# The sparse branch's values once per head, as two halves of 64 queries, with three banks for scores and one for turned probabilities, in a hybrid decoder block

## The chip, the cores and the metric

The kernel runs on one core of a Trainium2 chip, in one launch. The metric is the device time in microseconds (us). TensorE (PE, with its weight loads, PEld), VectorE (DVE), ScalarE (ACT), GpSimd (POOL) and SyncE (SP) each have a queue of their own, worked off in order, and wait for one another by semaphores. SBUF holds the operands, PSUM (eight banks of 128 partitions and 512 f32 columns) what TensorE writes.

## The reference

One decoder layer over 512 tokens of width 1024: an input projection, four heads of differential attention (the difference of two softmaxes) and eight heads of sparse attention beside it (three branches, mixed by gates), an output projection, and a gated feed-forward layer. Cut to what the change touches:

```python
h = rms_norm(x, norm1[l])
proj = h @ w_in[l]
# sparse group, 8 heads of 64 over 2 key/value groups; o_cmp from 31 compressed keys
sc = einsum('bgqcd,bgckld->bgqckl', q_c, kg) * scale + bias       # slc: all 8 blocks are selected, so
p = softmax(where(dist >= 0, sc, NEG))                            # this branch sees every earlier key
o_slc = einsum('bgqckl,bgckld->bgqcd', p, vg)
o_win = ...   # the same form with k_w, v_w and a window of 512
o = gates[..., 0:1] * o_cmp + gates[..., 1:2] * o_slc + gates[..., 2:3] * o_win
x = x + concatenate([o_diff, rms_norm(o, nsa_norm[l])], -1) @ w_out[l]
x = x + (silu(h2 @ w_gate) * (h2 @ w_up)) @ w_down                # h2 = rms_norm(x, norm2[l])
```

## The kernel before

**Tiles.** The 512 tokens are four tiles of 128 queries. Attention is cut into 100 slots, `(kind, head, branch, i)`: `nsa` for a sparse head, branch b (0 selected, 1 window) and tile i of queries; `diff` for a head of the differential group, its two maps b = 0 and 1; `cmp` for the compressed branch. Tile i sees i + 1 blocks of 128 keys. `plan_slots` lays the four tiles of a sparse head and branch one after another, and between such groups the two slots of a differential tile.

**A slot's way.** TensorE makes the scores (L961, L962; L950 for `cmp`), VectorE adds the bias and takes the extremum (L1676), ScalarE the exponential into E (L1283). TensorE transposes each block of 128 x 128 probabilities (`turn_probs`, L977) into a bank, ScalarE copies that to PT (`copy_turned`, L1295), TensorE multiplies PT, as the stationary operand of 128 columns, with the values of 64 columns (`values`, L1001), and VectorE scales the result and adds it up in `mix` (`gather`, L1726, L1729). A slot of `diff` goes the same way with 128 columns of values, its first map is not transposed, and ScalarE gathers it (L1305).

**Banks.** Two for projections, two for scores (`SCORE[s % 2]`), two for transposed probabilities (`TURN[n % 2]`), two for outputs (`OUTP[n % 2]`), where n counts the slots that are transposed, 84 in all.

**Order.** TensorE's steps are written out; in step s stand, in this order, the transposes of slot s - 3, the scores of slot s, as many pieces of the projections as `STEP_PIECES[s]` says (a table of 0 to 9 per step; a piece is 3 to 6 matmuls), and the values of slot s - 4. ScalarE's step has the copy of slot s - 3, the high parts of a projection, the exponential of slot s, the gathering of a `diff` slot, and then the casts `w_hi<-raw` of weights whose place came free (L1202). What the transposes and scores wait for:

```python
if n >= 2:
    pe.wait_ge(s_pt, n - 1)        # turn_probs: the copy before the last one
elif s >= 2:
    pe.wait_ge(s_exp, s - 1)       # scores: the exponential of slot s - 2
```

After the slots (about 43 to 275 us) follow the output projection and the feed-forward layer (L821 to L823, L840 to L842, L1159 to L1161), in which weights come in as sums made by DMA. A matrix product in f32 is two passes of weight load and matmul in the profile; those in fp32r are one. All matmuls of the slots use the whole array. Narrower tiles of it stand in one small job, `hc`, with 64 weight columns (L923) and 32 (L926), both with 64 moving columns.

## Time and profile before

| | |
|---|---|
| time, median of 3 runs | 651.25 us (651.13 to 651.65) |
| the profiled execution: time | 652.01 us |
| the profiled execution: span | 650.2 us |
| granted TensorE clock, mean | 0.999 |
| TensorE busy | 638.5 us, 98% |
| VectorE, ScalarE, GpSimd busy | 452.8, 354.5, 245.5 us |

The span runs from the first to the last instruction; what the execution took beyond it lies around them. A group's line gives its source line, engine, operation, output and inputs, and how often it ran. A matmul's duration has its passage through the array in it, so neighbours overlap: what one costs is the distance from its start to the next one's.

### The profile page before, as it was taken

What the parts mean: (1) busy time and instruction counts of PE and PEld (TensorE: products, weight loads), DVE (VectorE), ACT (ScalarE), POOL (GpSimd) and SP (SyncE); (2) the same over time, 40 slices, a digit from 0 to 9 for tenths busy, and PEclk for the clock granted to TensorE, in tenths of its full rate; (3) what the DMA queues carried; (4) which work ended last, traced back from release to release, by engine and by line L of the source; (5) the groups of instructions that cost most, each with busy time, mean ns of one, the idle gap of its engine ahead of it and who ended that gap; (6) DMA issues with size and microseconds to landing.
All of it is one profiled execution on the core that took longest, in us unless ns stands there. A gap on an engine that the chain in (4) does not pass through costs nothing.

```text
span 650.2 us, 11350 instructions
## 1 busy us (share of the span) xinstructions
PE 638.5 (98%) x4029; PEld 571.1 (88%) x4029; DVE 452.8 (70%) x957; ACT 354.5 (55%) x697; POOL 245.5 (38%) x152
## 2 busy tenths in 40 slices
PE   8999999999999999999999999999999999999996
PEld 7888998988899887888888899999999998888884
DVE  5435437655656887634279898888988898788984
ACT  7646435879565568625332464444454456655653
POOL 4766344575161542453302103435353320121521
PEclk9999999999999999999999999999999999999999
DMA  8979979479997998997399957878777668989813
GB/s 245 274 177 232 256 201 230 109 196 329 278 233 174 228 203 217 188 229 206 111 305 283 257 162 245 256 231 253 219 241 216 198 219 318 318 243 257 291 64 129
DMA packets 116007, 146.58 MB, mean 225 GB/s; under 512 B 5252, under 2 KB 73968, under 8 KB 115952
## 3 DMA queue, kind: packets, MB, share of 16 engines
q1 hardware_dynamic: 96936, 110.49, 53.9%
q0 software_dynamic: 16352, 30.84, 27.2%
q10 hardware_dynamic: 2664, 4.53, 2.0%
q8 instruction: 33, 0.54, 0.3%
q14 instruction: 22, 0.18, 0.1%
HBM read 139.53 MB, written 59.00 MB: 305 GB/s over the span
## 4 chain that ended last, share of the span: by engine, by line
PE 95%; DVE 2%; DMA 1%; issue 1%; POOL 1%; ACT 0%; DVEq 0%; ACTq 0%; POOLq 0%
PE bank L821 10%; PE bank L823 10%; PE bank L822 10%; PE bank L1161 8%; PE bank L1159 8%; PE bank L1160 8%; PE bank L840 7%; PE bank L842 7%; PE bank L841 7%; PE bank L1001 6%; PE bank L977 3%; PE bank L961 3%; PE bank L962 2%; PE bank L1040 1%; DMA rows<-in_cmp_pos_v_dram 1%
## 5 line engine op out<-in xcount | busy, mean ns | idle before, releaser
L766 POOL TENSOR_TENSOR w_lo<-raw,w_hi 128x1024 fp32r<-128x1024 f32 (+1 forms) x63 | 156.9, 2493 | 225.6 <-ACT w_hi L1202 224.7
L1202 ACT CAST w_hi<-raw 128x1024 fp32r<-128x1024 f32 (+2 forms) x123 | 127.1, 1039 | 123.2 <-PE bank L1161 44.9
L1676 DVE CUSTOM_DVE_ANT_0 bank<-bank,bias 128x128 f32<-128x128 f32 (+3 forms) x96 | 47.6, 497 | 75.8 <-PE bank L962 40.0
L1833 DVE TENSOR_TENSOR w_lo<-raw,w_hi 128x1024 fp32r<-128x1024 f32 (+1 forms) x61 | 72.9, 1195 | 12.9 <-ACT w_hi L1202 12.9
L840 PE MATMUL bank<-xT_hi,w_hi 128*128 128x512 f32 x200 | 79.9, 399 | 0.0
L842 PE MATMUL bank<-xT_hi,w_lo 128*128 128x512 f32 x200 | 78.7, 394 | 0.0
L841 PE MATMUL bank<-xT_lo,w_hi 128*128 128x512 f32 x200 | 78.6, 393 | 0.0
L1159 PE MATMUL bank<-xs,w_hi 128*128 128x256 f32 x256 | 72.3, 282 | 0.0
L1161 PE MATMUL bank<-xs,w_lo 128*128 128x256 f32 x256 | 72.2, 282 | 0.0
L1160 PE MATMUL bank<-xs,w_hi 128*128 128x256 f32 x256 | 72.2, 282 | 0.0
L787 POOL DMA_DIRECT2D down_sums<-in_w_down_dram x21 | 23.3, 1111 | 109.6 <-DMA down_sums<-in_w_down_dram 54.9
L1283 ACT ACTIVATE E<-bank,nmax 128x128 f32<-128x128 f32 (+3 forms) x80 | 42.5, 531 | 29.1 <-DVE nmax L1676 28.2
L1295 ACT COPY PT<-bank 128x384 f32<-128x384 f32 (+3 forms) x84 | 35.4, 421 | 26.7 <-PE bank L977 26.7
L1161 PEld LDWEIGHTS bank<-xs,w_lo 128*128 128x128 f32 x256 | 48.7, 190 | 0.0
L1159 PEld LDWEIGHTS bank<-xs,w_hi 128*128 128x128 f32 x256 | 48.6, 190 | 0.0
L1160 PEld LDWEIGHTS bank<-xs,w_hi 128*128 128x128 f32 x256 | 48.6, 190 | 0.0
L1001 PEld LDWEIGHTS bank<-v_nsa,PT 128*128 128x128 f32 x320 | 43.4, 191 | 5.8 <-issue 2.5
L842 PEld LDWEIGHTS bank<-xT_hi,w_lo 128*128 128x128 f32 x200 | 37.6, 188 | 8.6
L1001 PE MATMUL bank<-v_nsa,PT 128*128 128x64 f32 x320 | 43.4, 266 | 1.6 <-issue 0.9
L840 PEld LDWEIGHTS bank<-xT_hi,w_hi 128*128 128x128 f32 x200 | 37.7, 188 | 6.9
L841 PEld LDWEIGHTS bank<-xT_lo,w_hi 128*128 128x128 f32 x200 | 37.7, 189 | 6.8
L823 PE MATMUL bank<-w_hi,form_lo_a 128*128 128x512 f32 x98 | 38.4, 392 | 0.0
(287 smaller groups left out, 1703.8 us busy)
## 6 DMA issues: line engine op xcount, KB each, us to landing
raw<-mixed_sums SPq DMA_DIRECT2D x32, 512.0 KB, 4.8
raw<-in_w_gate_dram SPq DMA_DIRECT2D x22, 512.0 KB, 4.8
raw<-in_w_in_dram SPq DMA_DIRECT2D x20, 512.0 KB, 5.5
down_sums<-in_w_down_dram POOLq DMA_DIRECT2D x17, 512.0 KB, 8.7
mixed_sums<-in_w_up_dram SPq DMA_DIRECT2D x16, 512.0 KB, 10.8
mixed_sums<-in_w_gate_dram SPq DMA_DIRECT2D x16, 512.0 KB, 9.1
mixed_sums<-mixed_sums POOLq DMA_DIRECT2D x16, 512.0 KB, 12.6
raw<-in_w_up_dram SPq DMA_DIRECT2D x14, 512.0 KB, 4.8
```

The costliest lines, as they stand in the source:

```text
L766: nc.gpsimd.tensor_tensor(wv_lo(k)[:, 0:n], raw_at(k)[:, 0:n], wv_hi(k)[:, 0:n].bitcast(F32), ALU.subtract).then_inc(s_split, 1)
L821: nc.tensor.matmul(o, a_hi, b_hi, start=first, stop=False)
L823: return nc.tensor.matmul(o, a_lo, b_hi, start=False, stop=last)
L840: nc.tensor.matmul(bank[:, :], hi, xT_hi[:, kt, :], start=kt == 0, stop=False)
L841: nc.tensor.matmul(bank[:, :], hi, xT_lo[:, kt, :], start=False, stop=False)
L842: return nc.tensor.matmul(bank[:, :], lo, xT_hi[:, kt, :], start=False, stop=kt == KT - 1)
L1001: mm = nc.tensor.matmul(bank[:, 0:v.shape[1]], PT[:, n % 2, j * P:(j + 1) * P], v, start=j == 0, stop=j == i)
L1159: nc.tensor.matmul(o, wv_hi(k)[:, w], x_hi(a)[:, kt, :], start=kt == 0, stop=False)
L1160: nc.tensor.matmul(o, wv_hi(k)[:, w], x_lo(a)[:, kt, :], start=False, stop=False)
L1161: mm = nc.tensor.matmul(o, wv_lo(k)[:, w], x_hi(a)[:, kt, :], start=False, stop=kt == 3)
L1202: nc.scalar.copy(wv_hi(k)[:, 0:n], raw_at(k)[:, 0:n]).then_inc(s_whi, 1)
L1833: nc.vector.tensor_tensor(wv_lo(k)[:, 0:n], raw_at(k)[:, 0:n], wv_hi(k)[:, 0:n].bitcast(F32), ALU.subtract).then_inc(s_dlo, 1)
```

## The change

It has five parts.

1. `values` no longer runs once per slot of the sparse branch but once per unit. A unit is the four slots of a head and branch, except for the last such group, whose four slots stay units of their own, as do the slots of `diff` and `cmp`. So 15 groups of four become 15 units; the values of all four tiles stand where those of the fourth stood, and those of the first three are gone from their steps.
2. In such a unit each block of 128 queries is multiplied as two halves of 64, the first to partitions 0 to 63 of the output bank, the second to 64 to 127, so that each uses a tile of 128 rows and 64 columns of the array; the four query tiles lie side by side in the bank. 150 matmuls become 300.
3. `SCORE` has three banks, `TURN` one: transposes wait for the last copy, scores for the exponential of slot s - 3. Outputs alternate over two banks by units.
4. The copied probabilities of a unit all have to stay, so they lie in PT (1024 columns) and sq (512), by `place_of_probs`; a copy waits for the unit whose values read its place (`held_by`). `gather` works off a unit's four tiles at once.
5. Of head 3 of the differential group the keys are projected before the queries. A memset of sq is gone, and the products for lambda go to `lam_in`.

`STEP_PIECES` and the order within a step are as before.

```diff
-             ("dq", 3), ("dk", 3), ("mt", 4), ("mt", 6), ("mt", 5)]
+             ("dk", 3), ("dq", 3), ("mt", 4), ("mt", 6), ("mt", 5)]
...
-    of_upto = [sum(1 for x_ in turned[:n + 1] if slots[x_][0] != "diff") for n in range(len(turned))]
-    od_upto = [n + 1 - of_upto[n] for n in range(len(turned))]
+    last_group = [s for s in range(last_nsa - NT + 1, last_nsa + 1)]
+    units = []
+    for s in turned:
+        if slots[s][0] != "nsa" or s in last_group:
+            units.append((s,))
+        elif slots[s][3] == NT - 1:
+            units.append(tuple(range(s - NT + 1, s + 1)))
+    unit_at = {u[-1]: n for n, u in enumerate(units)}
+    unit_of = {s: n for n, u in enumerate(units) for s in u}
+    of_upto = [sum(1 for u in units[:n + 1] if slots[u[0]][0] != "diff") for n in range(len(units))]
+    od_upto = [n + 1 - of_upto[n] for n in range(len(units))]
+    def place_of_probs(s):
+
+        kind, h, b, i = slots[s]
+        if kind == "cmp":
+            return 0, 6 * P, 2 * P
+        if kind == "diff":
+            return (0, 0, (i + 1) * P) if s > last_nsa and i % 2 == 0 else (1, 0, (i + 1) * P)
+        if i == NT - 1:
+            return 1, 0, NT * P
+        first = 6 * P if i == 0 and s < last_free and (s // NT) % 2 else (0, P, 3 * P)[i]
+        return 0, first, (i + 1) * P
+
+    def held_by(s):
+
+        which, lo, n = place_of_probs(s)
+        mine = [unit_of[x_] for x_ in range(s) if x_ in turn and place_of_probs(x_)[0] == which
+                and place_of_probs(x_)[1] < lo + n and lo < sum(place_of_probs(x_)[1:])]
+        return max(mine, default=None)
...
-        PROJ, SCORE, TURN, OUTP = ps[0:2], ps[2:4], ps[4:6], ps[6:8]
+        PROJ, SCORE, TURN, OUTP = ps[0:2], ps[2:5], ps[5], ps[6:8]
...
-            PT = sb("PT", [P, 2, 512], F32, attention)
+            PT = sb("PT", [P, 1024], F32, attention)
...
+        def probs(s):
+
+            which, lo, n = place_of_probs(s)
+            return (PT, sq)[which][:, lo:lo + n]
...
-                bank = SCORE[s % 2]
+                bank = SCORE[s % 3]
                 pe.wait_ge(s_evac, needed(slots[s], ("q", "k", "dq", "dk", "hc")))
                 if kind == "diff":
                     pe.wait_ge(s_dup[h], 32)
-                if s >= 2 and slots[s - 2][0] == "diff" and slots[s - 2][2] == 1:
-                    pe.wait_ge(s_comb, sum(1 for z in slots[:s - 1] if z[0] == "diff" and z[2] == 1))
-                elif s >= 2:
-                    pe.wait_ge(s_exp, s - 1)
+                if s >= 3 and slots[s - 3][0] == "diff" and slots[s - 3][2] == 1:
+                    pe.wait_ge(s_comb, sum(1 for z in slots[:s - 2] if z[0] == "diff" and z[2] == 1))
+                elif s >= 3:
+                    pe.wait_ge(s_exp, s - 2)
...
-                if n >= 2:
-                    pe.wait_ge(s_pt, n - 1)
+                if n >= 1:
+                    pe.wait_ge(s_pt, n)
                 for j in range(2 if kind == "cmp" else i + 1):
-                    mm = nc.tensor.transpose(TURN[n % 2][:, j * P:(j + 1) * P], E[:, s % E_SLOTS, j * P:(j + 1) * P],
+                    mm = nc.tensor.transpose(TURN[:, j * P:(j + 1) * P], E[:, s % E_SLOTS, j * P:(j + 1) * P],
                                              ident[:, :])
                 mm.then_inc(s_turn, 1)
...
             def values(s):
-                if s not in turn:
+                if s not in unit_at:
                     return
-                kind, h, b, i = slots[s]
-                n = turn[s]
+                n = unit_at[s]
+                kind, h, b, _ = slots[s]
                 bank = OUTP[n % 2]
                 pe.wait_ge(s_evac, needed(slots[s], ("dv",)))
-                pe.wait_ge(s_pt, n + 1)
-                if n >= 2 and slots[turned[n - 2]][0] == "diff":
+                pe.wait_ge(s_pt, turn[s] + 1)
+                if n >= 2 and slots[units[n - 2][0]][0] == "diff":
                     pe.wait_ge(s_odf, od_upto[n - 2])
                 elif n >= 2:
                     pe.wait_ge(s_of, of_upto[n - 2])
+                g = h // HEADS_PER_GROUP
                 if kind == "cmp":
                     for g in range(GROUPS):
-                        mm = nc.tensor.matmul(bank[:, g * 256:(g + 1) * 256], PT[:, n % 2, g * P:(g + 1) * P],
+                        mm = nc.tensor.matmul(bank[:, g * 256:(g + 1) * 256], probs(s)[:, g * P:(g + 1) * P],
                                               vc_bd[:, g, :], start=True, stop=True)
+                elif len(units[n]) > 1:
+
+                    for s_ in units[n]:
+                        i = slots[s_][3]
+                        for j in range(i + 1):
+                            v = v_nsa[:, b, j, g * HD:(g + 1) * HD]
+                            for half in (0, HD):
+                                mm = nc.tensor.matmul(bank[half:half + HD, i * HD:(i + 1) * HD],
+                                                      probs(s_)[:, j * P + half:j * P + half + HD], v,
+                                                      start=j == 0, stop=j == i)
                 else:
-                    g = h // HEADS_PER_GROUP
+                    i = slots[s][3]
                     for j in range(i + 1):
                         v = v_nsa[:, b, j, g * HD:(g + 1) * HD] if kind == "nsa" else v_diff[:, j, h * P:(h + 1) * P]
-                        mm = nc.tensor.matmul(bank[:, 0:v.shape[1]], PT[:, n % 2, j * P:(j + 1) * P], v,
+                        mm = nc.tensor.matmul(bank[:, 0:v.shape[1]], probs(s)[:, j * P:(j + 1) * P], v,
                                               start=j == 0, stop=j == i)
                 mm.then_inc(s_pv, 1)
...
-                if n >= 2:
-                    act.wait_ge(s_pv, n - 1)
-                nc.scalar.copy(PT[:, n % 2, 0:w], TURN[n % 2][:, 0:w]).then_inc(s_pt, 1)
+                if held_by(s) is not None:
+                    act.wait_ge(s_pv, held_by(s) + 1)
+                nc.scalar.copy(probs(s), TURN[:, 0:w]).then_inc(s_pt, 1)
...
-                    m = mix[:, i, 512 + h * HD:512 + (h + 1) * HD]
-                    if b == 0 and h < late_head:
-                        nc.vector.tensor_scalar(m, bank[:, 0:HD], coef[:, s:s + 1], None, ALU.mult).then_inc(s_of, 1)
-                    else:
+                    if b or h >= late_head:
                         dve.wait_ge(s_of, of_upto[n] - 1)
-                        nc.vector.scalar_tensor_tensor(out=m, in0=bank[:, 0:HD], scalar=coef[:, s:s + 1], in1=m,
-                                                       op0=ALU.mult, op1=ALU.add).then_inc(s_of, 1)
+                    for s_ in units[n]:
+                        i = slots[s_][3]
+                        m = mix[:, i, 512 + h * HD:512 + (h + 1) * HD]
+                        z = bank[:, i * HD:(i + 1) * HD] if len(units[n]) > 1 else bank[:, 0:HD]
+                        if b == 0 and h < late_head:
+                            ins = nc.vector.tensor_scalar(m, z, coef[:, s_:s_ + 1], None, ALU.mult)
+                        else:
+                            ins = nc.vector.scalar_tensor_tensor(out=m, in0=z, scalar=coef[:, s_:s_ + 1], in1=m,
+                                                                 op0=ALU.mult, op1=ALU.add)
+                    ins.then_inc(s_of, 1)
...
-            nc.vector.memset(vc_bd[:, :, :], 0.0)
-            link(nc.vector.memset(sq[:, :], 0.0))
+            link(nc.vector.memset(vc_bd[:, :, :], 0.0))
```

Two places show the order before and now. The first is TensorE's queue in the steps 69 to 71, where the four tiles of head 6, branch 0, have been scored and no pieces of projections stand between. `E` are probabilities, `PT` and `sq` turned ones, `v_nsa` values, `vc_bd` and `kc_s` belong to the compressed branch. Before:

```order
L1001 MATMUL bank<-v_nsa,PT 128x64
L977 MATMUL bank<-ident,E 128x128 x3
L961 MATMUL bank<-k_diff,q_diff 128x128
L962 MATMUL bank<-k_diff,q_diff 128x128
L1001 MATMUL bank<-v_nsa,PT 128x64 x2
L977 MATMUL bank<-ident,E 128x128 x4
L961 MATMUL bank<-k_diff,q_diff 128x128
L962 MATMUL bank<-k_diff,q_diff 128x128
L1001 MATMUL bank<-v_nsa,PT 128x64 x3
L977 MATMUL bank<-ident,E 128x128 x2
L950 MATMUL bank<-kc_s,q_nsa 128x2x32 x8
```

Now:

```order
L1010 MATMUL bank<-ident,E 128x128 x3
L994 MATMUL bank<-k_diff,q_diff 128x128
L995 MATMUL bank<-k_diff,q_diff 128x128
L1010 MATMUL bank<-ident,E 128x128 x4
L994 MATMUL bank<-k_diff,q_diff 128x128
L995 MATMUL bank<-k_diff,q_diff 128x128
L1010 MATMUL bank<-ident,E 128x128 x2
L983 MATMUL bank<-kc_s,q_nsa 128x2x32 x8
```

The values of one, two and three blocks are gone from between the transposes. They stand, with those of the fourth tile, behind the pieces of step 71:

```order
L873 MATMUL bank<-xT_hi,w_hi 128x512
L874 MATMUL bank<-xT_lo,w_hi 128x512
L875 MATMUL bank<-xT_hi,w_lo 128x512
L1038 MATMUL bank<-v_nsa,PT 64x64 x12
L1038 MATMUL bank<-v_nsa,sq 64x64 x8
L994 MATMUL bank<-k_nsa,q_nsa 128x128
L995 MATMUL bank<-k_nsa,q_nsa 128x128
```

So 20 matmuls of 64 x 64 stand in a row, where 1, 2, 3 and 4 of 128 x 64 stood in four steps.

The second place is VectorE's queue while it works on the bias of heads 0 and 1, between the first and the second making of coefficients (`coef`). The gathers are those to `mix`. Before:

```order
L1676 ISA bank,nmax<-bank,bias 128x256
L1676 ISA nmax 128x1
L1726 TENSOR_SCALAR mix<-bank,coef 128x64
L1638 TENSOR_TENSOR k_diff<-bank,k_diff 64x512
L1676 ISA bank,nmax<-bank,bias 128x384
L1676 ISA nmax 128x1
L1726 TENSOR_SCALAR mix<-bank,coef 128x64
L1638 TENSOR_TENSOR k_diff<-bank,k_diff 64x512
L1676 ISA bank,nmax<-bank,bias 128x512
L1676 ISA nmax 128x1
L1726 TENSOR_SCALAR mix<-bank,coef 128x64
L1676 ISA bank,nmax<-bank,bias 128x128
```

Now:

```order
L1720 ISA bank,nmax<-bank,bias 128x256
L1720 ISA nmax 128x1
L1682 TENSOR_TENSOR k_diff<-bank,k_diff 64x512
L1720 ISA bank,nmax<-bank,bias 128x384
L1720 ISA nmax 128x1
L1682 TENSOR_TENSOR k_diff<-bank,k_diff 64x512
L1720 ISA bank,nmax<-bank,bias 128x512
L1720 ISA nmax 128x1
L1720 ISA bank,nmax<-bank,bias 128x128
L1720 ISA nmax 128x1
L1775 TENSOR_SCALAR mix<-bank,coef 128x64 x4
L1742 RECIPROCAL ssum<-ssum 128x4
```

Four gathers follow the bias of the first slot of the group after the next; before, one stood after the bias of each slot.

## Rows read from the trace of the kernel before

**Rows 1.** The page of the profiled execution: span, busy time of TensorE, chain that ended last.

```profile
span 650.2 us, 11350 instructions
...
PE 638.5 (98%) x4029; PEld 571.1 (88%) x4029; DVE 452.8 (70%) x957; ACT 354.5 (55%) x697; POOL 245.5 (38%) x152
...
PE 95%; DVE 2%; DMA 1%; issue 1%; POOL 1%; ACT 0%; DVEq 0%; ACTq 0%; POOLq 0%
```

**Rows 2.** Busy time by stretch: us, engine busy (instructions), PEclk, DMA share, GB/s.

```profile
225.00:250.00 25.00, 23.99 (x159) 20.67 (x159) 21.39 (x82) 17.66 (x52) 10.11 (x8) 1.00 0.97 195
...
300.00:400.00 100.00, 100.00 (x547) 86.23 (x546) 73.46 (x105) 45.12 (x61) 23.24 (x16) 1.00 0.78 214
```

**Rows 3.** One line, L1001: the sparse branch's values; durations ns min/median/max, first and last start.

```profile
L1001 PEld LDWEIGHTS bank<-v_nsa,PT x320: 186/192/192, 51.7 to 250.1; 128*128 128x128 f32 x160
L1001 PE MATMUL bank<-v_nsa,PT x320: 217/275/323, 51.9 to 250.2; 128*128 128x64 f32 x160
```

**Rows 4.** Timeline of TensorE's matmuls from 206.5 us: start us, us, engine, line.

```profile
206.70 0.33 PE L1001 MATMUL bank<-v_nsa,PT 128*128 128x64 f32 x2
206.87 0.50 PE L977 MATMUL bank<-ident,E 128*128 128x128 f32 x3
207.12 0.31 PE L961 MATMUL bank<-k_diff,q_diff 128*128 128x128 f32 x1
...
207.38 0.60 PE L1001 MATMUL bank<-v_nsa,PT 128*128 128x64 f32 x4
207.82 0.61 PE L977 MATMUL bank<-ident,E 128*128 128x128 f32 x4
208.18 0.30 PE L961 MATMUL bank<-k_diff,q_diff 128*128 128x128 f32 x1
...
208.44 0.83 PE L1001 MATMUL bank<-v_nsa,PT 128*128 128x64 f32 x6
209.10 0.39 PE L977 MATMUL bank<-ident,E 128*128 128x128 f32 x2
```

**Rows 5.** Timeline of weight loads (PEld), 162.5 to 165 us, narrow tiles.

```profile
163.26 0.31 PEld L923 LDWEIGHTS bank<-mix,w 128*64 128x64 f32 x4 [0.48 <-DVE mix L1603]
163.63 0.47 PEld L926 LDWEIGHTS bank<-w,mix 128*32 128x32 f32 x8
164.20 0.19 PEld L840 LDWEIGHTS bank<-xT_hi,w_hi 128*128 128x128 f32 x1
164.31 0.19 PEld L841 LDWEIGHTS bank<-xT_lo,w_hi 128*128 128x128 f32 x1
```

**Rows 6.** Timeline of the matmuls (PE) of the same stretch.

```profile
163.29 0.42 PE L923 MATMUL bank<-mix,w 128*64 128x64 f32 x4
163.64 0.63 PE L926 MATMUL bank<-w,mix 128*32 128x64 f32 x8
```

**Rows 7.** Timeline of ScalarE, 206.5 to 211.5 us.

```profile
207.40 0.48 ACT L1295 COPY PT<-bank 128x384 f32<-128x384 f32 x1 [0.42 <-PE bank L977]
...
207.97 0.37 ACT L1283 ACTIVATE E<-bank,nmax 128x128 f32<-128x128 f32 x1
...
208.33 1.98 ACT L1202 CAST w_hi<-raw 128x1024 fp32r<-128x1024 f32 x2
210.21 0.59 ACT L1295 COPY PT<-bank 128x512 f32<-128x512 f32 x1
```

**Rows 8.** Timeline of ScalarE, 70 to 77 us.

```profile
74.62 1.05 ACT L1202 CAST w_hi<-raw 128x1024 fp32r<-128x1024 f32 x1 [3.65 <-DMA raw<-in_w_in_dram]
75.57 0.36 ACT L1295 COPY PT<-bank 128x256 f32<-128x256 f32 x1
```

**Rows 9.** Timeline of TensorE, 73 to 74 us.

```profile
73.46 0.50 PE L977 MATMUL bank<-ident,E 128*128 128x128 f32 x3
```

**Rows 10.** Timeline of ScalarE, 244 to 247 us.

```profile
245.46 0.51 ACT L1295 COPY PT<-bank 128x384 f32<-128x384 f32 x1
```

**Rows 11.** Timeline of TensorE, 244 to 247 us.

```profile
245.61 0.61 PE L977 MATMUL bank<-ident,E 128*128 128x128 f32 x4
```

More of the change, by code:

```diff
@@ L288, in hymba_block @@
     last_diff_qk = {h: max(i for i, x_ in enumerate(slots) if x_[:2] == ("diff", h)) for h in range(DIFF_HEADS)}
+    last_free = min(i for i, x_ in enumerate(slots) if x_[0] == "diff")
     cmp_slot = [i for i, x_ in enumerate(slots) if x_[0] == "cmp"]
@@ L1660, in add_bias @@
                 kind, h, b, i = slots[s]
-                bank = SCORE[s % 2]
+                bank = SCORE[s % 3]
                 dve.wait_ge(s_qk, s + 1)
```

27 lines of the change are left out of this document (14 added, 13 removed).

## The prediction

> **What bounds the kernel now.** I read the page first. TensorE is busy for 98% of a span of 650.2 us, and it makes 95% of the chain that ended last [rows 1]. A busy share of a pipelined engine can hide pauses, so I went on to the stretches: even at its loosest, from 225 to 250 us, TensorE is busy for 23.99 of 25 us, and from 300 us on for all of it; ScalarE and VectorE stand far below, and the granted clock is 1.00, the 2.4 GHz level [rows 2]. So nearly each microsecond that leaves or enters TensorE's queue leaves or enters the time. The values of the sparse branch stand there as 320 pairs of weight load and matmul (each f32 matmul of the code is two of them) between 51.7 and 250.2 us [rows 3]; all that changes lies in that stretch. The profiled execution took 652.0 us, the median of the runs is 651.25 us, 0.8 less. The sum is made against 652.0 and then lowered by 0.8.
>
> **Part 1, the values of 15 of the 16 heads-and-branches.** What they cost now is the time from their first matmul to the transposes that follow: 0.17 us for one block of keys (206.70 to 206.87), 0.44 for two (207.38 to 207.82), 0.66 for three (208.44 to 209.10) [rows 4]; for four I estimate 0.88, a third more than for three. That is 2.15 us per head, at 0.11 us a pass. A pass streams only 64 columns there; what it waits for is its load of 128 weight columns, as the narrow tiles show: four passes with 64 weight columns load within 0.31 us, eight with 32 within 0.47 [rows 5], and their matmuls, with the same 64 moving columns, take 0.42 and 0.63 us, so four passes more cost 0.21, or 0.053 each [rows 6]. A pass with half the weight columns is thus worth 0.053 to 0.06; I take 0.055.
>
> The change makes 20 small matmuls, 40 passes, out of 10 matmuls, 20 passes. One after another they would take 40 x 0.055 = 2.2 us, which is no gain. The gain hangs on the two halves, which stand on different columns of the array, running at once: 1.1 us. No row shows two halves at once, so the bounds are 1.1 and 2.2. I take 1.1, since the two write separate halves of a bank's partitions and nothing in one needs the other.
>
> To this comes the change of tile shape, once in and once out. The eight narrow matmuls end at 164.27; the last began some 0.22 earlier (the shortest duration of such a matmul is 217 ns), at 164.05, and streams for 0.05. The load of L840 starts at 164.20 and the load behind it at 164.31 [rows 3, 5, 6]. So there is a hole of 0.10 before the load, and 0.21 before anything streams. Without a change of shape, loads lie under the matmul ahead. I take 0.15 for each way, 0.3 a head, with bounds of 0 and 0.42.
>
> So 1.4 us a head take the place of 2.15: **-0.75 x 15 = -11.2 us**, with bounds of -15.8 (no cost of changing shape) and +5.2 (halves one after another, 2.5 a head; +7.4 with the dearest change of shape).
>
> On the first term, the Trainium skill (TensorE: Matmul & The Clock Gate, Part 3) says that matmuls on separate column tiles run concurrently, and gives 2.38x for three tiles with 512 moving columns; scaled to two tiles, 1.6x, 40 passes would take 1.4 us and the term would be an estimated -6.7 us. No row here shows it. On the second, it says (TensorEngine Tiling (Array Packing), Key Properties) that a change of tiling mode drains TensorE. The trace agrees only in part: the load at 164.20 starts before the last narrow matmul has ended at 164.27 [rows 5, 6]; a full drain would add 0.07 each way, 2 us in all.
>
> **Part 2, one bank for the turned probabilities.** This is what costs. Transposes for slot n+1 open a step of TensorE, and now they wait until ScalarE has copied slot n out of the only bank. Behind that wait stand, in TensorE's queue, the scores of the step, its pieces of projection, and all else. Until now they waited for the copy before the last. So wherever the trace shows a copy ending after the next transposes had begun, TensorE would have stood.
>
> The place at 206.87 shows how. These transposes are copied from 207.40 to 207.88; the next start at 207.82, and those after at 209.10, while their bank's copy ends at 210.80, 1.70 us late, since ScalarE has exponentials and two casts of weights (1.98 us) ahead of it [rows 4, 7]. Between the two, TensorE now does 0.44 and 0.66 us of values, which the change takes from there and puts after the last slot. So TensorE would stand for 2.8 us where the first term credited 1.1 as saved.
>
> I took all 83 pairs of a copy (L1295) and the next transposes (L977) from the timeline. In 22 the copy ends later, from the largest, 2.47 us (75.93 against 73.46) [rows 8, 9], to the last, 0.36 (245.97 against 245.61) [rows 10, 11]; the sum is 17.4 us. A pause also moves the transposes behind it, so of neighbours only the largest counts. That leaves twelve places: 2.47, 0.63, 1.23, 2.31, 1.67, 0.07, 0.11, 1.70, 0.23, 1.04, 0.75 and 1.04, together 13.2 us. At seven of them values leave the steps just ahead of the wait (three times 0.17, once 0.44, three times 1.1: +4.3 us), a thirteenth becomes late by that (+0.4), and at four a full set of values comes to stand there, 0.55 more than now (-2.2 us). 13.2 + 4.3 + 0.4 - 2.2 = 15.7, so **+16 us**. The bounds: if ScalarE used each pause to get ahead, so that later ones shrink, some 6 us; if each late copy counted, 17.4 + 2.5 = 20.
>
> **Part 3, what costs nothing.** A third bank for scores lets them wait for the exponentials of three slots earlier in place of two; it can give back what TensorE idles from 225 to 250 us, 1.0 us at most [rows 2], and nothing where the transposes, which stand ahead of the scores, already wait. Outputs are gathered by VectorE four at once; the number is the same, and VectorE is under 21.4 of 25 us at its busiest here [rows 2]. If that cover went, four gathers in a row would make one score's bias late by about a microsecond, once a head. The probabilities now lie in two tiles; a copy waits for the values that read its place, which have been issued a step earlier. The keys of head 3 are made before the queries, and their doubling DMA stands one place earlier in POOL's queue; nobody waits there.
>
> **Sum.** 652.0 - 11.2 + 16 = 656.8 us, and 656.0 as a median. Its own range, with halves at once, is 651 to 661.
>
> **The rivals.**
> *The pauses are small* (the other side). ScalarE's lag comes from casts and table work that it could do while TensorE stands; at 74.62 it had stood 3.65 us for a load from DRAM [rows 8], and such a wait need not come again once TensorE is later. Then pauses come to 6 us and the time to 652.0 - 11.2 + 6 - 0.8 = 646.0. It decides from the point where pauses sum to less than 11.2 us. Against it: at 207.40 ScalarE was waiting for TensorE's own transposes, so the lag there starts anew and moves along with any pause [rows 7].
> *The halves take turns.* If the loads of the two tiles share one path, part 1 is +5.2 and the time 652.0 + 5.2 + 16 - 0.8 = 672.4 us. For it: in this kernel a pass with few moving columns is bound by its load. Against: it would need two tiles with separate columns to exclude each other.
> *No change*: pauses that eat just what the halves gain; it is the edge between the first two.
>
> **How the numbers follow.** The sum as forecast 0.47, small pauses 0.28, turns 0.20, no change 0.05. About 0.2% (1.3 us) is what a measurement can tell from nothing. Faster holds the small pauses and a sliver of the forecast's lower end, 0.31; within 0.2% 0.06; slower 0.63. The range takes in small pauses with 2 us below them and the turns: 644 to 672.
>
> **What the profile after would show.** Part 1 right: 40 narrow passes within 1.1 to 1.4 us, loads of the two halves overlapping; wrong: 0.055 from one pass to the next. Part 2 right: TensorE idle ahead of transposes until a copy of ScalarE ends, a dozen times, 16 us in all, and busy for some 5% less of 50 to 250 us; wrong if it idles there under 11 us. Right or wrong, nothing should change after 275 us but the start. The forecast falls above all if ScalarE's copies follow the transposes at once.

## The result and the profile after

The changed kernel takes 661.34 us (median of four runs, 660.22 to 669.89), the kernel before 651.23 us beside it (651.13 to 651.65). The ratio over the runs (not that of the medians, 1.0155) is 1.0183, with an interval of 1.0097 to 1.0268. By the medians it is slower by 10.1 us, where 4.8 were forecast; that lies in the stated range of 644 to 672 and 0.3 above the forecast's own, 651 to 661. The profiled execution is the one of 669.89 us; the other three lie between 660.2 and 662.0, and most of the difference has a cause of its own, shown below.

First the page of the changed kernel. It answers to [rows 1].

```profile
span 668.1 us, 11856 instructions
...
PE 637.0 (95%) x4329; PEld 561.0 (84%) x4329; DVE 452.4 (68%) x956; ACT 356.0 (53%) x697; POOL 244.3 (37%) x152
...
PEclk9999799999999879999999999999999999999999
...
PE 84%; DMA 5%; ACT 4%; DVE 3%; issue 3%; POOL 2%; SPq 0%; DVEq 0%; ACTq 0%
...
L1010 PE MATMUL bank<-ident,E 128*128 128x128 f32 x208 | 38.8, 285 | 20.1 <-ACT PT L1339 11.4
```

TensorE falls from 98% to 95% of the span, and from 95% to 84% of the chain that ended last. The rest of the chain has gone to ScalarE and to the transfers and VectorE work that ScalarE waits for. The row of L1010 says where: 20.1 us of idle time ahead of the transposes, most of it ended by a copy of ScalarE (L1339).

The waits of TensorE in the same kernel (line, what it waited for, us in total, times, longest):

```profile
PE bank L1010 <- ACT PT L1339: 11.4, 13, 3.9
PE bank L1010 <- ACT sq L1339: 8.5, 5, 2.7
```

Together 19.9 us in 18 waits. No row of this view has scores (L994) waiting; in the kernel before they waited three times:

```profile
PE bank L961 <- DVE E L1711: 1.5, 3, 0.9
```

By stretch, with the windows of [rows 2] and those around them:

```profile
43.00:100.00 57.00, 52.69 (x397) 45.86 (x396) 22.89 (x86) 27.46 (x68) 27.52 (x20) 0.94 0.87 212
...
225.00:250.00 25.00, 21.87 (x140) 18.27 (x141) 16.75 (x69) 9.93 (x30) 8.67 (x8) 0.86 1.05 209
...
300.00:400.00 100.00, 100.00 (x479) 83.03 (x478) 63.04 (x92) 42.06 (x63) 24.25 (x15) 1.00 0.82 212
```

From 300 us on TensorE is as busy as before, at the same clock. Before that, two columns have changed: TensorE's busy time, and PEclk, the granted clock, which stood at 1.00 in every row of [rows 2] and now falls to 0.94 and 0.86. Narrower windows show that this is not a small fall over a long time; in three places the clock is at its lower level, 1.2 GHz:

```profile
76.00:83.00 7.00, 6.17 (x29) 6.20 (x30) 1.86 (x5) 3.39 (x10) 3.44 (x2) 0.51 1.01 294
...
219.40:222.80 3.40, 3.40 (x39) 2.54 (x39) 2.01 (x7) 0.38 (x1) 3.40 (x4) 0.50 0.89 289
236.50:243.30 6.80, 5.90 (x19) 4.84 (x19) 3.80 (x10) 2.65 (x7) 2.35 (x1) 0.50 1.10 229
```

The first begins inside a pause of 3.9 us that ends at 76.8, the second 1.7 us behind a pause of 2.1, the third inside a pause of 2.7 that ends at 237.4. A matmul of L873 with 512 moving columns starts 0.42 to 0.43 us before the next one there, in place of 0.23. So work at half clock takes twice as long, and the 17 us lose 8.5 us at most; TensorE is busy for 15.5 of them.

**The values.** The timeline of TensorE at a unit of four slots (start, us, engine, line):

```profile
59.76 0.39 PE L875 MATMUL bank<-xT_hi,w_lo 128*128 128x512 f32 x1
60.07 0.92 PE L1038 MATMUL bank<-v_nsa,PT 128*64 128x64 f32 x24
60.82 0.64 PE L1038 MATMUL bank<-v_nsa,sq 128*64 128x64 f32 x16
61.39 0.44 PE L1010 MATMUL bank<-ident,E 128*128 128x128 f32 x2
```

L875 begins at 59.76 and streams for 0.23 (the distance of its neighbours), to 59.99; 1.40 us later the transposes begin. Forecast were 1.4 us a head. What this saves against the kernel before is another question, taken up behind the experiments. The 40 passes begin in pairs, the two halves of a pair some 6 ns apart and the pairs every 58 ns, so the halves do run at once. The Trainium skill (TensorE: Matmul & The Clock Gate, Part 3) says that matmuls on separate column tiles run concurrently; the trace agrees, and more fully than the 1.6 times that had been scaled from it: one after another at 58 ns, 40 passes would take 2.3 us, and they take 1.2.

**The wait.** The place of [rows 4, 7] stands in the changed kernel at 213.6 us. TensorE:

```profile
213.61 0.49 PE L1010 MATMUL bank<-ident,E 128*128 128x128 f32 x3
...
214.76 0.63 PE L1010 MATMUL bank<-ident,E 128*128 128x128 f32 x4 [0.49 <-ACT PT L1339]
...
217.67 0.41 PE L1010 MATMUL bank<-ident,E 128*128 128x128 f32 x2 [2.11 <-ACT sq L1339]
```

and ScalarE:

```profile
214.14 0.48 ACT L1339 COPY PT<-bank 128x384 f32<-128x384 f32 x1 [0.24 <-PE bank L1010]
...
214.71 0.37 ACT L1327 ACTIVATE E<-bank,nmax 128x128 f32<-128x128 f32 x1
...
215.06 1.98 ACT L1246 CAST w_hi<-raw 128x1024 fp32r<-128x1024 f32 x2
216.94 0.58 ACT L1339 COPY sq<-bank 128x512 f32<-128x512 f32 x1
```

An exponential and two casts still stand ahead of the copy, which ends at 217.52; the transposes that need the only bank begin at 217.67. The two pauses, 0.49 and 2.11, make 2.6 us; 2.8 were forecast for this place.

### The profile page after: what moved, and what is told of

It is laid out like the page before. It is cut to its first block, busy times and chain, and to the rows that moved or that the text cites. A ratio compares the mean times of both kernels' runs of the same rounds, so it can differ in the third digit from the quotient of the medians.

```text
span 668.1 us, 11856 instructions
## 1 busy us (share of the span) xinstructions
PE 637.0 (95%) x4329; PEld 561.0 (84%) x4329; DVE 452.4 (68%) x956; ACT 356.0 (53%) x697; POOL 244.3 (37%) x152
## 4 chain that ended last, share of the span: by engine, by line
PE 84%; DMA 5%; ACT 4%; DVE 3%; issue 3%; POOL 2%; SPq 0%; DVEq 0%; ACTq 0%
PE bank L854 9%; PE bank L856 9%; PE bank L855 9%; PE bank L1205 8%; PE bank L1203 8%; PE bank L1204 8%; PE bank L873 6%; PE bank L875 5%; PE bank L874 5%; DMA raw<-in_w_in_dram 3%; PE bank L1010 3%; PE bank L1038 2%; PE bank L994 1%; PE bank L995 1%; PE bank L1045 1%
## 5 line engine op out<-in xcount | busy, mean ns | idle before, releaser
L799 POOL TENSOR_TENSOR w_lo<-raw,w_hi 128x1024 fp32r<-128x1024 f32 (+1 forms) x63 | 155.1, 2465 | 248.0 <-ACT w_hi L1246 247.2
L1882 DVE TENSOR_TENSOR w_lo<-raw,w_hi 128x1024 fp32r<-128x1024 f32 (+1 forms) x61 | 74.8, 1226 | 24.1 <-ACT w_hi L1246 24.0
L873 PE MATMUL bank<-xT_hi,w_hi 128*128 128x512 f32 x200 | 80.9, 404 | 0.0
L875 PE MATMUL bank<-xT_hi,w_lo 128*128 128x512 f32 x200 | 79.7, 398 | 0.0
L1010 PE MATMUL bank<-ident,E 128*128 128x128 f32 x208 | 38.8, 285 | 20.1 <-ACT PT L1339 11.4
L1010 PEld LDWEIGHTS bank<-ident,E 128*128 128x128 f32 x208 | 24.9, 144 | 29.2 <-issue 23.3
L875 PEld LDWEIGHTS bank<-xT_hi,w_lo 128*128 128x128 f32 x200 | 38.1, 191 | 8.8
L873 PEld LDWEIGHTS bank<-xT_hi,w_hi 128*128 128x128 f32 x200 | 38.1, 190 | 7.0
L1205 PE MATMUL bank<-xa,w_lo 128*128 128x256 f32 x128 | 36.1, 282 | 0.0
## 6 DMA issues: line engine op xcount, KB each, us to landing
mixed_sums<-mixed_sums POOLq DMA_DIRECT2D x16, 512.0 KB, 13.6
```

The lines of the kernel that those rows point to most:

```text
L799: nc.gpsimd.tensor_tensor(wv_lo(k)[:, 0:n], raw_at(k)[:, 0:n], wv_hi(k)[:, 0:n].bitcast(F32), ALU.subtract).then_inc(s_split, 1)
L873: nc.tensor.matmul(bank[:, :], hi, xT_hi[:, kt, :], start=kt == 0, stop=False)
L875: return nc.tensor.matmul(bank[:, :], lo, xT_hi[:, kt, :], start=False, stop=kt == KT - 1)
L1010: mm = nc.tensor.transpose(TURN[:, j * P:(j + 1) * P], E[:, s % E_SLOTS, j * P:(j + 1) * P], ident[:, :])
L1205: mm = nc.tensor.matmul(o, wv_lo(k)[:, w], x_hi(a)[:, kt, :], start=False, stop=kt == 3)
L1882: nc.vector.tensor_tensor(wv_lo(k)[:, 0:n], raw_at(k)[:, 0:n], wv_hi(k)[:, 0:n].bitcast(F32), ALU.subtract).then_inc(s_dlo, 1)
```

## Experiments

All edits are against the changed kernel, if nothing else is said. e1 to e4, e5 to e8 and e9 to e12 are three groups, each with its own runs of the kernel before on the same chip (651.27, 650.96 and 651.24 us); ratios are to those. A difference between two groups, and one to the changed kernel, goes across chips. The experiments leave no work out. "Pauses" are TensorE's waits ahead of transposes and scores in the profiled execution, "at half clock" is how long the clock was at 1.2 GHz between 43 and 300 us there.

| run | median us | lowest, highest | ratio, 95% interval | pauses us | at half clock us |
|---|---|---|---|---|---|
| the kernel before | 651.23 | 651.13, 651.65 | 1 | 1.5 | 0 |
| the changed kernel | 661.34 | 660.22, 669.89 | 1.0183, 1.0097 to 1.0268 | 19.9 | 17.0 |
| e1, two banks each, units kept | 648.86 | 647.09, 652.84 | 0.9970, 0.9952 to 0.9987 | 9.2 | 6.8 |
| e2, banks alone | 664.82 | 661.45, 667.75 | 1.0205, 1.0165 to 1.0244 | 9.2 | 13.7 |
| e3, whole blocks | 683.08 | 678.73, 685.11 | 1.0465, 1.0419 to 1.0510 | 15.0 | 37.5 |
| e4, scores first | 654.35 | 653.39, 655.19 | 1.0045, 1.0029 to 1.0061 | 10.8 | 6.8 |
| e5, e1 and e4 | 649.00 | 648.40, 651.58 | 0.9967, 0.9950 to 0.9985 | 7.7 | 3.4 |
| e6, fourteen steps of e1 retuned | 652.20 | 649.90, 656.70 | 1.0019, 0.9998 to 1.0041 | 9.7 | 6.9 |
| e7, halves in each slot | 654.77 | 653.94, 657.41 | 1.0049, 1.0021 to 1.0078 | 2.9 | 0 |
| e8, e1 with halves in turn | 662.99 | 661.00, 664.05 | 1.0173, 1.0143 to 1.0202 | 6.8 | 3.4 |
| e9, e1 with four pieces moved | 645.80 | 645.58, 646.04 | 0.9915, 0.9902 to 0.9928 | 5.5 | 0 |
| e10, order of the jobs back | 664.60 | 663.43, 664.70 | 1.0200, 1.0186 to 1.0213 | 16.0 | 13.6 |
| e11, e1 with whole blocks | 662.31 | 658.00, 663.94 | 1.0143, 1.0116 to 1.0169 | 6.7 | 13.7 |
| e12, e5 with four pieces moved | 645.66 | 645.14, 650.16 | 0.9932, 0.9907 to 0.9957 | 5.6 | 0 |

(In e6 two waits ahead of projections, 5.3 us, are counted with the pauses.)

**e1: the banks undone, the units and halves kept.**

```diff
-        PROJ, SCORE, TURN, OUTP = ps[0:2], ps[2:5], ps[5], ps[6:8]
+        PROJ, SCORE, TURN, OUTP = ps[0:2], ps[2:4], ps[4:6], ps[6:8]
...
-                if n >= 1:
-                    pe.wait_ge(s_pt, n)
+                if n >= 2:
+                    pe.wait_ge(s_pt, n - 1)
```

> The changed kernel with the banks of before: two for scores, two for turned probabilities; units and halves stay. Theory (the halves gain 11 us, the one bank costs some 20 us of pauses and part of the clock): the pauses ahead of transposes go, granted clock back to 0.999, 641 to 644 us, TensorE's idle time ahead of transposes under 3 us. Rival A (values collected once per head leave steps too light, whatever the banks): the pauses stay, ahead of scores or transposes, 652 us or more. Rival B (the halves or their change of tile shape cost what they gain): about 651 us with no pauses.

Measured: 648.86 us, 12.5 less than the changed kernel, and the first version that is faster than the kernel before. The waits of its profile:

```profile
PE bank L994 <- DVE E L1755: 4.2, 5, 1.2
PE bank L1010 <- ACT PT L1339: 1.9, 1, 1.9
PE bank L983 <- ACT E L1327: 1.7, 1, 1.7
PE bank L994 <- ACT E L1327: 1.4, 2, 0.9
```

The waits for ScalarE's copies are down to one of 1.9 us, and that one has a cause of its own: in this profile, the slowest of ten runs, the weights for a cast came late.

```profile
74.79 1.04 ACT L1246 CAST w_hi<-raw 128x1024 fp32r<-128x1024 f32 x1 [5.09 <-DMA raw<-in_w_in_dram]
...
76.25 0.63 PE L1010 MATMUL bank<-ident,E 128*128 128x128 f32 x4 [1.85 <-ACT PT L1339]
```

But 7.3 us now stand ahead of scores, where the kernel before had 1.5: steps that gave their values away are too short for the exponential or the combination of two slots earlier (e9 puts this to the test). So the single bank is the cause of the loss; this run and e2 show it from both sides. The expected 641 to 644 us and clock of 0.999 were missed (5 to 8 us, and 0.993 to 0.998), as was the time of each rival. But rival A has part of its mechanism right: light steps cost pauses, whatever the banks.

**e2: the kernel before with the banks of the change**, three for scores and one for turned probabilities, and nothing else (the diff is that of e1 the other way round).

> The kernel before with nothing changed but the banks: three for scores, one for turned probabilities. Theory: the late copies of the trace of before turn into pauses of 13 to 17 us, and the clock falls in the longest; 664 to 670 us. Rival A (light steps are the cause): values still stand in every step, so 652 to 655 us. Rival B says the same as theory here.

Measured: 664.82 us, 13.6 more than the kernel before, with 9.2 us in 11 waits of L977 for the copy L1295. The banks alone cost it. The time is the expected one but the pauses are not (13 to 17 us were): the clock, 13.7 us at its lower level, made up for them. No run has three banks for scores and two for turned probabilities, as eight banks do not suffice for it; all that the third can have given back here is the 1.5 us of waits ahead of scores.

**e3: units, one bank, but whole blocks of 128 queries.**

```diff
-                            for half in (0, HD):
-                                mm = nc.tensor.matmul(bank[half:half + HD, i * HD:(i + 1) * HD],
-                                                      probs(s_)[:, j * P + half:j * P + half + HD], v,
-                                                      start=j == 0, stop=j == i)
+                            mm = nc.tensor.matmul(bank[:, i * HD:(i + 1) * HD],
+                                                  probs(s_)[:, j * P:(j + 1) * P], v,
+                                                  start=j == 0, stop=j == i)
```

> The changed kernel without halves: per unit 10 matmuls of 128 x 64 in a row in place of 20 of 64 x 64. Theory: a unit costs 20 x 0.11 = 2.2 us in place of 1.3 to 1.4, so 15 x 0.8 = 12 us more, of which pauses behind the unit may take back up to 4: 669 to 673 us. Rival B (halves gain nothing net): 661 us or less.

Measured: 683.08 us, 10 above the expected range. Losing the halves costs 21.7 us, 11 more than the values themselves explain (10.6 us, by e11). The pauses are 15.0 us, but the clock was at its lower level in five stretches, 37.5 us in all. The longest:

```profile
222.30:236.00 13.70, 13.68 (x51) 12.27 (x52) 5.84 (x25) 2.52 (x10) 7.90 (x7) 0.50 0.87 220
```

Within that stretch TensorE is busy all the time; the low clock outlasts the pause ahead of it. Half of it, 18.8 us, is 10.3 more than the 8.5 of the changed kernel's profile; with 10.6 for the values and 4.9 less of pauses that makes 16.0, and the spans of the two profiles differ by 15.1.

**e4: scores of slot s ahead of the transposes of slot s-3** in a step of TensorE.

```diff
-                if 3 <= s < n_slots + 3:
-                    turn_probs(s - 3)
                 if s < n_slots:
                     scores(s)
+                if 3 <= s < n_slots + 3:
+                    turn_probs(s - 3)
```

> The changed kernel with the scores of a step ahead of its transposes. Theory: where transposes wait for the one bank, the scores (0.25 to 0.46 us) now lie in the pause, at some 18 places, and what ScalarE waits for comes earlier; 653 to 657 us. If the pauses were set by ScalarE's lag alone and not by the wait at the head of a step, no change: 661 us. Rival A: 659 to 661 us.

Measured: 654.35 us. With one bank still, work that doesn't need it stands ahead of the wait: pauses fall to 10.8 us, half-clock time to 6.8, and 7 of the 10 us are back.

**e5: e1 and e4 together.**

> The kernel with two banks each for scores and turned probabilities (e1) and the scores of a step ahead of its transposes. In e1 what is left of the pauses stands ahead of scores, which wait for the exponential or the combination of slot s - 2. Theory: with scores first, the transposes are held up behind them as well, so nothing is gained: 648 to 652 us. Rival (what ScalarE and VectorE get earlier is worth more, as in e4): 645 us or less.

Measured: 649.00 us, as expected and no different from e1 (648.86). With two banks the transposes have little to wait for, and their place matters little.

**e6: e1, with pieces of projection moved into the steps that idle**, at fourteen steps of the table STEP_PIECES.

```diff
-               4, 2, 1, 0, 3, 2, 9, 1, 2, 1, 1, 2, 2, 1, 0, 3, 2, 0, 1, 0, 0, 2, 3, 1, 2, 0, 1, 1,
-               3, 1, 3, 3, 1, 1, 2, 0, 2, 3, 1, 0, 3, 0, 0, 2, 0, 0, 2, 1, 3, 0, 0, 3, 2, 1, 0, 0,
-               2, 0, 0, 1, 0, 1, 1, 0, 4, 0, 2, 1, 4, 0, 4, 0, 2, 1, 4)
+               4, 2, 1, 0, 3, 2, 9, 1, 2, 1, 1, 2, 3, 0, 0, 3, 1, 1, 1, 0, 0, 2, 3, 1, 3, 0, 0, 1,
+               3, 1, 3, 3, 1, 1, 2, 0, 3, 2, 1, 0, 3, 0, 1, 1, 0, 0, 2, 1, 3, 0, 1, 2, 2, 1, 0, 0,
+               1, 0, 1, 1, 0, 1, 1, 0, 4, 0, 2, 1, 4, 0, 4, 0, 2, 1, 4)
```

> e1 with eight pieces of the projections shifted by one to three steps into steps that lost their values (into steps 40, 45, 52, 64, 70, 78, 86, out of 41, 44, 54, 65, 71, 79, 84). Theory (the rest of the gain is eaten by light steps, and by the clock that falls after long pauses): pauses ahead of scores from 8 to 4 us, no fall of the clock near 225 us, 643 to 646 us. Rival (the pauses are ScalarE's and VectorE's total work, and only change place): 648 to 650 us.

Measured: 652.20 us, worse than e1 and outside what theory and rival had said. The waits show why:

```profile
PE bank L914 <- DVE q_diff L1677: 3.1, 1, 3.1
PE bank L956 <- DVE mix L1647: 2.2, 1, 2.2
PE bank L994 <- DVE E L1755: 1.9, 4, 1.0
PE bank L994 <- ACT E L1327: 1.5, 3, 0.9
```

The pauses ahead of scores fell to 4.4 us. But two jobs (L914 and L956) came forward to a place where VectorE had not made their input, and the clock fell for 3.4 us at each.

**e7: the kernel before, with halves in each slot's own step.**

```diff
+                            for half in (0, HD):
+                                mm = nc.tensor.matmul(bank[half:half + HD, 0:HD],
+                                                      PT[:, n % 2, j * P + half:j * P + half + HD], v,
+                                                      start=j == 0, stop=j == i)
```

> The kernel before with nothing but the halves: each slot of the sparse branch multiplies its blocks as two halves of 64 queries, in its own step, banks as before. Theory: 40 passes at 0.029 us and four times a change of tile shape, in and out, at 0.25 to 0.3 us, make 2.2 to 2.4 us per head in place of 2.15: 651 to 655 us. If a change of shape cost a full drain each way (0.4 us and more), 658 us or more; if it cost nothing, 637 us.

Measured: 654.77 us, 3.8 slower than before: the halves save here as well, but each slot pays the change of tile shape.

```profile
209.10 0.28 PE L823 MATMUL bank<-w_hi,xT_lo 128*128 128x256 f32 x1
209.31 0.34 PE L1003 MATMUL bank<-v_nsa,PT 128*64 128x64 f32 x4
209.58 0.55 PE L977 MATMUL bank<-ident,E 128*128 128x128 f32 x3
```

L823 streams for 0.12 (the distance of its neighbours), to 209.22; the halves begin at 209.31 and the transposes at 209.58. One block of keys takes 0.36 us in place of 0.17, and the transposes behind it another 0.05 more. Two and three blocks lose a little or nothing, and only four gain. What a whole head pays is the distance between its fourth values and the next head's, where TensorE waits for nothing: 87.35 to 100.45 in this run, and in the kernel before

```profile
86.62 1.00 PE L1001 MATMUL bank<-v_nsa,PT 128*128 128x64 f32 x8
...
99.41 1.00 PE L1001 MATMUL bank<-v_nsa,PT 128*128 128x64 f32 x8
```

That is 13.10 us in place of 12.79; over five such heads the mean is 0.30 more, 4.9 us in 16 heads. All waits of TensorE between 43 and 300 us are 3.3 in place of 3.6 us, which leaves 4.6, against 3.8 measured. This is what collecting is for: two changes of shape for ten blocks in place of eight.

**e8: e1, with all first halves of a unit ahead of all second halves.**

```diff
-                    for s_ in units[n]:
-                        for j in range(i + 1):
-                            for half in (0, HD):
+                    for half in (0, HD):
+                        for s_ in units[n]:
+                            for j in range(i + 1):
```

> e1 with all first halves of a unit ahead of all second halves; the same 20 matmuls. Theory (halves overlap only where they alternate): 40 passes at 0.055 us, 1.1 us more per unit, 16 us in all, of which pauses behind them give back some 3: 660 to 665 us. If TensorE finds the overlap by itself, 649 us.

Measured: 662.99 us, 14.1 more than e1, with the same matmuls and no more pauses. A unit takes 2.3 us (59.63 to 61.92) in place of 1.3, which is 14.7 us in 15 units. The halves run at once only where they stand next to each other in TensorE's queue. The timeline has both cases:

```profile
59.63 0.91 PE L1038 MATMUL bank<-v_nsa,PT 128*64 128x64 f32 x12
60.38 0.46 PE L1038 MATMUL bank<-v_nsa,sq 128*64 128x64 f32 x5
...
60.72 0.22 PE L1038 MATMUL bank<-v_nsa,PT 128*64 128x64 f32 x1
60.73 0.22 PE L1038 MATMUL bank<-v_nsa,sq 128*64 128x64 f32 x1
```

Twelve passes of one half take 0.75 us; where the last of the first halves (operand sq) meet the first of the second (PT), pairs start within 10 ns.

**e9: e1, with four of the moves of e6** (steps 52, 64, 70 and 78 get a piece from 54, 65, 71 and 79).

> The changed kernel with two banks for scores and two for turned probabilities, and four moves of one piece of projection each, into the steps 52, 64, 70 and 78 from 54, 65, 71 and 79. Theory (what is left of TensorE's pauses there comes from steps that lost their values and are now too light for the exponentials): pauses ahead of scores fall from 7 us to 4 or less, none comes up ahead of a projection, one fall of the clock at most in this stretch, and the time is 645 to 648 us. Rival (moves only shift pauses, as six of the moves before did): pauses stay at 7 us and the time at 649 or more.

Measured: 645.80 us, ratio 0.9915: faster than both kernels, by 5.4 us than the one before. Its waits and its row from 225 to 250 us:

```profile
PE bank L994 <- DVE E L1755: 3.4, 5, 1.2
...
PE bank L994 <- ACT E L1327: 1.1, 2, 0.9
PE bank L983 <- ACT E L1327: 1.0, 1, 1.0
...
225.00:250.00 25.00, 22.17 (x172) 18.45 (x171) 19.78 (x77) 18.99 (x56) 9.72 (x8) 1.00 1.07 258
```

Pauses are at 5.5 us, over the 4 expected, but the granted clock is 1.00 in all windows. The spans of the two profiles, e1 and e9, differ by 7.2 (651.0 and 643.8), and not all of it comes from the moves: the late weights at 74.79 in e1 hold 2.3 us of its pauses and one of its two falls of the clock, 1.7. The rest is the moves': 1.4 us of pauses and 1.7 of the clock, 3.1 together, as much as the medians differ.

**e10: the keys of head 3 made after its queries again.**

```diff
-             ("dk", 3), ("dq", 3), ("mt", 4), ("mt", 6), ("mt", 5)]
+             ("dq", 3), ("dk", 3), ("mt", 4), ("mt", 6), ("mt", 5)]
```

> The changed kernel with the queries of head 3 made before its keys again, as in the kernel before. Theory (the order of these two jobs costs and gives nothing): 659 to 663 us, within 2 us of the changed kernel, with the same pauses ahead of the transposes (18 to 21 us in the profile). Rival (the doubling of the keys is what some of the pauses hang on): a pause ahead of the scores of head 3 of a microsecond or more, and the time away from the changed kernel's by 3 us or more.

Measured: 664.60 us. That is 3.3 above the changed kernel's median, outside the theory's range. The pauses ahead of transposes are the changed kernel's, place by place (2.1 us in place of 2.1, 2.7 for 2.7, 1.8 for 1.8), and the rival's pause at the scores of head 3 isn't there; only the one of 3.9 us is missing. What differs in time is the clock: 0.989 to 0.991 over the whole run, against 0.994 to 0.996 in the undisturbed runs of the changed kernel, which is 3.3 us of 660. Behind the same pause the clock fell for 6.8 us here and 3.4 there. Whether the order of the jobs has a part in that is open: the two kernels were not timed side by side.

This profile also explains most of the 669.89 us. In the changed kernel's profiled execution ScalarE stands for a transfer of weights from DRAM:

```profile
75.37 1.04 ACT L1246 CAST w_hi<-raw 128x1024 fp32r<-128x1024 f32 x1 [5.15 <-DMA raw<-in_w_in_dram]
76.32 0.36 ACT L1339 COPY PT<-bank 128x256 f32<-128x256 f32 x1
```

and in e10 the same cast:

```profile
70.29 1.05 ACT L1246 CAST w_hi<-raw 128x1024 fp32r<-128x1024 f32 x1 [0.19 <-DMA raw<-in_w_in_dram]
```

In the kernel before, a wait of 3.65 us at this cast [rows 8] was followed by no wait of the transposes, and in e1, also with two banks, one of 5.09 by 1.9 us. With one bank a wait of 5.15 makes 3.9 us of pause, and 6.8 at half clock behind it, 7.3 of the 9.2 us by which this execution lies above the next ones. When the weights come in time, none of it is there. Why they come late in some executions is open; the order of the two jobs does not decide it, as both orders have late ones.

**e11: e1 with whole blocks** (the diff of e3).

> Values collected per head, with whole blocks of 128 queries in place of halves, and two banks for scores and two for turned probabilities. Theory (the halves at once are the whole gain, collecting is none): a head's values take 2.2 us in place of 1.3, which is 13 us in 15 heads over the kernel with halves and two banks; some pauses ahead of scores stay, so 655 to 662 us, above the kernel before. Rival (collecting by itself gives something, by fewer changes of operands and waits): 651 or less.

Measured: 662.31 us, 13.4 more than e1 and 0.3 above the expected range. A unit takes 2.2 us (59.42 to 61.60), 0.86 more than with halves, but the halves give back 0.09 of this in the hole ahead of them and 0.05 in the transposes behind. The distance between two heads' values shows it again, 84.81 to 97.69 in this run, and in e1

```profile
87.79 0.92 PE L1038 MATMUL bank<-v_nsa,PT 128*64 128x64 f32 x24
...
100.00 0.92 PE L1038 MATMUL bank<-v_nsa,PT 128*64 128x64 f32 x24
```

That is 12.88 and 12.21 us, where the kernel before has 12.79 (e7). Over five such heads whole blocks take 0.12 more than the kernel before, and over six the halves 0.58 less: +1.8 and -8.8 us in 15 heads, 10.6 apart. So collecting alone gives nothing, and the halves are the whole gain. The six runs split: two took 658.0 and 658.1 at a clock of 0.999, four 662.3 to 663.9 at 0.987 to 0.993. The same program gains or loses 4 to 6 us by whether the clock falls. The two without a fall lie 6.8 us above the kernel before: 1.8 of values and 5.2 more of pauses.

**e12: e5 with the four moves of e9.**

> The kernel with the four moves of pieces, and scores of a slot ahead of the transposes of three slots earlier. Theory (with two banks for turned probabilities the transposes wait for nothing that matters, so their place is worth under 1 us, and the moves do as without it): 645 to 648 us, within 1.5 us of the one with transposes first. Rival (scores that start earlier meet exponentials that are not done, and the moves were chosen for the other order): 649 or more, with over 7 us of pauses ahead of scores.

Measured: 645.66 us, within 0.2 of e9; two of six runs lie at 649.3 and 650.2, with a clock of 0.995 to 0.997 against 0.998 to 0.999. There is nothing to choose between the two orders but that e9's runs lie closer together.

## Why the prediction was half right

**Part 1, the halves: right in kind, 2.4 us too large.** -11.2 us were forecast, from 1.4 us a head in place of 2.15. The 1.4 is what the trace has. The 2.15 is not: it was read at the one place of [rows 4], where scores of 128 columns stand ahead of two and of three blocks, and its 0.88 for four blocks was an estimate. At most heads the kernel before has 0.17, 0.39, 0.61 and 0.84 us, 2.01 together, and the transposes behind the halves take 0.05 longer than those behind whole blocks. Measured over whole heads it is -8.8 us (e11). e8 minus e1 is 14.1 us, where 16.4 were forecast. The two changes of shape were taken at 0.3 a head; 0.09 stands ahead of the halves (59.99 to 60.07, and the same in e7), some 0.15 between the last pair and the transposes beyond the 0.06 of a pair, and 0.05 behind. The Trainium skill (TensorEngine Tiling (Array Packing), Key Properties) has a change of tiling mode drain TensorE; by the ends that the trace models, e7's halves begin at 209.31, before L823 ends at 209.38, so it agrees only in part, as in [rows 5, 6].

**Part 2, the single bank: right in its kind, its 16 us partly by luck.** 16 us in 13 places were forecast; 16.0 in 17 waits are there in e10, the changed kernel but for the order of two jobs, and 19.9 in 18 in the changed kernel's profiled execution. But 2.47 of the forecast is the cast that waits for late weights [rows 8], and in e10 they came in time: like with like, 13.2 were forecast and 16.0 came. With late weights this one place costs 3.9. Too small was what the values leave behind. e2 leaves them in their steps and has 9.2 us of pauses, where the forecast's places make 10.7 without the late weights; taking them out adds 6.8, where 2.5 were forecast. The bound that ScalarE would use the pauses to get ahead was wrong, and with it the rival that ends faster.

**The step that failed is the sum.** It holds only what enters or leaves TensorE's queue, at the clock of [rows 2], 1.00. It priced a pause at its own length. The granted clock fell in the loaded part of the kernel, most often in or soon behind long pauses, and what TensorE does at half clock takes twice its time. With that third term, half of the time at the lower clock, with the values as measured over whole heads and with the pauses less the 1.5 us that the kernel before has itself, the spans come out as follows, from the 650.2 us before:

| run | values, us | pauses | clock | sum | span measured |
|---|---|---|---|---|---|
| the changed kernel | -8.8 | +18.4 | +8.5 | 668.3 | 668.1 |
| e10 | -8.8 | +14.5 | +6.8 | 662.7 | 662.8 |
| e4 | -8.8 | +9.3 | +3.4 | 654.1 | 653.3 |
| e1 | -8.8 | +7.7 | +3.4 | 652.5 | 651.0 |
| e5 | -8.8 | +6.2 | +1.7 | 649.3 | 646.9 |
| e6 | -8.8 | +8.2 | +3.4 | 653.0 | 650.6 |
| e9 | -8.8 | +4.0 | 0 | 645.4 | 643.8 |
| e12 | -8.8 | +4.1 | 0 | 645.5 | 643.8 |
| e2 | 0 | +7.7 | +6.9 | 664.8 | 664.1 |
| e3 | +1.8 | +13.5 | +18.8 | 684.3 | 683.2 |
| e11 | +1.8 | +5.2 | +6.9 | 664.1 | 662.1 |
| e8 | +5.8 | +5.3 | +1.7 | 663.0 | 661.0 |
| e7 | +4.9 | +1.4 | 0 | 656.5 | 653.0 |

Twelve of thirteen are within 2.4 us and e7 is 3.5 off. Nearly all sums are high, by 1.5 us in the mean, so a smaller term is missing: the 650.2 us are of an execution 0.8 us above its kernel's median, and its waits ahead of values (L1001), 1.6 us, are not in the pauses.

Three of the four runs of the changed kernel have a clock of 0.994 to 0.996 and a median of 660.7 us. They have lost 2.6 us to it (0.004 of 660, from the 0.999 of the kernel before); with the pauses of e10 the sum is 651.25 - 8.8 + 14.5 + 2.6 = 659.6, and 1.1 us stay unexplained. So of the 4.7 us between the forecast's 656.0 and 660.7, 2.4 are the halves and 2.6 the clock, less the 1.5 of pauses that went away.

**Part 3: right about the third bank, wrong about the cover.** Nothing of L994 waits in the changed kernel, nor any scores in e2; the third bank is worth 1.5 us there at most, and how much of that is its own no run shows. What Part 3 did not see is the other face of Part 1: values that leave a step leave it too light to cover exponentials, 7.3 us ahead of scores in e1. In the changed kernel this is hidden, because the transposes wait first. And one copy does wait for the values that read its place, 1.5 us at 260.6; the pause of 0.51 us that ends at 261.05 follows from it.

**The rivals.** Small pauses: refuted, they are 16 us or more. Halves in turn: refuted by the pairs in the trace, and e8 shows what it would have been. No change: refuted, by an interval of 1.0097 to 1.0268.

## What to carry to other kernels

A buffer count is priced by asking, for each use, when the releasing engine really ends, and what stands ahead of its release in its own queue: here casts of 2 us. A pause of TensorE in a loaded stretch costs more than its length if the granted clock falls behind it, so the clock is looked at beside each wait, and removing a pause can give more than its length (e1 to e9: 1.4 us of pauses and 1.7 of clock). What a group of instructions costs is measured over a whole period of the program and not at one place. And where work is taken out of a step, look at what it covered: filling four such steps gave 3.1 us (e1 to e9), more than the 2.4 us that halves and units had brought with the old banks (the kernel before to e1).

## What the runs showed of the hardware

- Two column tiles of 64 at once: f32 passes with 64 moving columns start in pairs 6 ns apart every 58 ns, as long as the two halves alternate in the queue; in blocks of one half each a pass takes 0.06 us (e8). The change of tile shape costs some 0.29 us for in and out together.
- The clock went to 1.2 GHz inside or up to 2 us behind gaps of 1.3 to 4.2 us between the starts of two neighbouring matmuls (4.20, 2.38 and 2.95 in the changed kernel, 2.13 and 1.93 in e1, 1.67 and 1.95 in e4, 1.72 and 1.30 in e2), but the length of the gap alone does not tell: there was no fall at one of 2.15 us at 258 us and one of 2.00 at 160 us in the changed kernel, nor at one of 1.92 at 156 us in e2, and in e2 it fell at 264.3 behind two of 1.04 and 0.81. It stayed low for 3.4 to 13.7 us, most of it with TensorE busy. In the profiled executions of the kernel before, e7, e9 and e12 it did not fall in this part.
- In e3, whose pauses are about those of e10 (15.0 and 16.0 us) and whose TensorE has more to do, the clock was low for 37.5 us against 13.6. Why whole blocks bring more falls than halves is open.
